# Shift and scale apart from the gate in two modulation blocks, bias added on TensorE

**Profiler page.** One profiled execution on the slowest core, in us unless ns is written; L12 is line 12 of the kernel. 1 busy time (PEld: TensorE's weight loads), 2 busy tenths in 40 slices (PEclk: granted clock), 3 DMA queues, 4 the chain that ended last, 5 costly groups with the idle time before them and its releaser, 6 DMA issues.

```text
span 1987.1 us, 29604 instructions
## 1 busy us (share of the span) xinstructions
PE 1773.6 (89%) x12358; PEld 1276.6 (64%) x12358; DVE 933.6 (47%) x1361; ACT 644.6 (32%) x863; POOL 521.1 (26%) x373
## 2 busy tenths in 40 slices
PE   5889999899769999999999679889997979979998
PEld 1789997696434434444444257668886759857887
DVE  3367643866632112222222556554456765665553
ACT  1445445342202111111111244444434342224442
POOL 0068887500333445444444100000000002300000
PEclk9899999899879999999999889889998989989999
DMA  9545552055499998989979522155554500013452
GB/s 396 192 147 191 184 182 102 22 198 219 175 424 423 417 374 333 371 320 391 376 300 387 223 106 106 43 188 188 184 184 155 174 22 25 4 64 138 184 187 105
DMA packets 65225, 417.52 MB, mean 210 GB/s; under 512 B 20624, under 2 KB 20640, under 8 KB 24528
## 3 DMA queue, kind: packets, MB, share of 16 engines
q0 software_dynamic: 38064, 221.17, 27.8%
q1 hardware_dynamic: 26624, 192.95, 26.4%
q10 hardware_dynamic: 416, 1.66, 0.2%
HBM read 554.11 MB, written 2.10 MB: 280 GB/s over the span
## 4 chain that ended last, share of the span: by engine, by line
PE 74%; DVE 10%; DMA 9%; ACT 3%; issue 3%; POOL 1%; SPq 0%; DVEq 0%; ACTq 0%; POOLq 0%
PE ps L1044 12%; PE ps L803 10%; PE ps L804 10%; PE ps L805 10%; PE ps L1063 6%; PE ps L840 4%; PE ps L839 4%; PE ps L841 4%; DMA ring<-in_weights 3%; PE ps L1077 3%; PE ps L1379 2%; DMA ring<-in_moe_gu,arena 1%; PE ps L1030 1%; PE ps L857 1%; DMA arena<-in_moe_dn,arena 1%
## 5 line engine op out<-in xcount | busy, mean ns | idle before, releaser
L804 PE MATMUL ps<-ring_lo,arena_r 128*128 128x512 f32 x888 | 355.5, 400 | 0.0
L1044 PE MATMUL ps<-arena 128*32 128x512 f32 (+2 forms) x832 | 245.1, 604 | 9.9 <-DMA spare<-in_moe_gu,arena 4.0
L841 PE MATMUL ps<-arena_r,ring_lo 128*128 128x256 f32 x768 | 217.5, 283 | 0.0
L803 PE MATMUL ps<-arena_r 128*128 128x512 f32 x528 | 211.3, 400 | 6.6 <-DVE arena_r L2055 6.6
L805 PE MATMUL ps<-arena_r 128*128 128x512 f32 x528 | 207.6, 393 | 0.0
L1044 PE MATMUL ps<-ring,arena 128*32 128x512 f32 (+2 forms) x560 | 202.3, 602 | 5.2 <-issue 2.2
L804 PEld LDWEIGHTS ps<-ring_lo,arena_r 128*128 128x128 f32 x888 | 171.5, 193 | 35.7
L2029 DVE TENSOR_TENSOR ring_lo<-ring,arena_r 128x2048 fp32r<-128x2048 f32 x66 | 150.7, 2292 | 77.7 <-ACT arena_r L1564 77.7
L1564 ACT ACTIVATE high<-ring 128x2048 fp32r<-128x2048 f32 x62 | 118.5, 1914 | 135.7 <-PE ps L839 69.6
L630 POOL TENSOR_TENSOR ring_lo<-ring,high 128x2048 fp32r<-128x2048 f32 x28 | 128.6, 4592 | 95.8 <-ACT high L1564 95.8
L839 PE MATMUL ps<-arena_r,high 128*128 128x256 f32 x512 | 144.4, 282 | 7.1 <-POOL ring_lo L630 6.2
(11 more groups left out here) (450 smaller groups left out, 3565.7 us busy)
## 6 DMA issues: line engine op xcount, KB each, us to landing
ring<-in_weights SPq DMA_DIRECT2D x183, 1024.0 KB, 4.8
arena<-in_b_ada POOLq DMA_DIRECT2D x2, 1536.0 KB, 13.4
arena<-in_ln POOLq DMA_DIRECT2D x2, 1024.0 KB, 7.7
arena<-in_lora POOLq DMA_DIRECT2D x1, 1152.0 KB, 5.5
arena<-in_x POOLq DMA_DIRECT2D x1, 1024.0 KB, 12.7
h_rows<-arena ACTq DMA_DIRECT2D x1, 1024.0 KB, 4.9
arena<-in_bands POOLq DMA_DIRECT2D x1, 1024.0 KB, 11.7
arena<-in_rw_kk_ka POOLq DMA_DIRECT2D x2, 512.0 KB, 7.5
```

The source lines that it names most:

```text
L803: head = pe.matmul(dst, hi, w, start=start, stop=False, skip_group_check=True)
L804: pe.matmul(dst, hi, rest, start=False, stop=False, skip_group_check=True)
L841: mm = pe.matmul(dst, rest, hi[:, k, :], start=False, stop=(k == count - 1))
L1044: mm = pe.matmul(pb("moe", mu("gu", i))[at, :], x_cols[:, k, at], gu_w[s % SETS][:, k * 512:(k + 1) * 512], start=(k == 0), stop=(k == KC ...
```

**Old kernel.**

| what | value |
|---|---|
| median of 3 runs | 1990.24 us (1988.3 to 1990.63) |
| profiled execution, own time | 1989.29 us |
| its span | 1987.1 us |
| mean granted TensorE clock | 0.946 |
| TensorE busy | 1773.6 us, 89% |
| VectorE, ScalarE, GpSimd busy | 933.6 us, 644.6 us, 521.1 us |
| bias transfers (2) | 1536 KB each, 13.4 us from issue to landing |
| DMA in the first 56 us | 0.98 of 16 engines, 399 GB/s |

**Reference program.**

```python
mod = jax.nn.silu(c) @ w_ada[l] + b_ada[l]          # c [1, 1024], w_ada [1024, 6144]
sh1, sc1, g1, sh2, sc2, g2 = jnp.split(mod[:, None, :], 6, axis=-1)
h = (layer_norm(x) * (1.0 + sc1) + sh1).astype(dtype)
mix = hybrid_mixer(h, w_in[l], ...)
x = (layer_norm(ALPHA * x + g1 * mix) * ln1_g[l] + ln1_b[l]).astype(dtype)
h = (layer_norm(x) * (1.0 + sc2) + sh2).astype(dtype)
ffn = moe_ffn(h, router_w[l], ...)
x = (layer_norm(ALPHA * x + g2 * ffn) * ln2_g[l] + ln2_b[l]).astype(dtype)
```

**Modification.** Each modulation stage keeps the 8 tiles of scale and shift, ordered scale, shift for the first 512 columns and then for the second. The gate's 4 tiles become stages of their own: gate1a and gate1b (2 tiles each) before and inside sc_out, gate2 (4 tiles) behind ada2. The bias is loaded once as 24 rows of 256 values and added by two small matmuls with a column of the identity into the partial sums. VectorE applies scale and shift to 512 columns at a time straight from PSUM, and the transposes are split into two halves.

```diff
-TILE_STAGES = [("ada1", 12), ("z", 8), ("xbc", 16), ("sc", 12), ("gates", 8), ("sc_out", 4), ("ssd_out", 8),
-               ("w_o", 4), ("ada2", 12), ("moe", 3), ("hy_in", 10), ("hy_out", 4),
+TILE_STAGES = [("ada1", 8), ("z", 8), ("xbc", 16), ("sc", 12), ("gates", 8), ("sc_out", 4), ("gate1a", 2), ("gate1b", 2),
+               ("ssd_out", 8),
+               ("w_o", 4), ("ada2", 8), ("gate2", 4), ("moe", 3), ("hy_in", 10), ("hy_out", 4),
...
+ADA_ROWS = {"ada1": 0, "gate1a": 8, "gate1b": 10, "ada2": 12, "gate2": 20}
...
+        def modulated(eng, stage, half):
+
+            was_read(eng, stage, 4 * half + 3)
...
+        ada_bias = buf(1)[0:24, D + 768:2 * D]
...
-            row(buf(5, 2)[:, 0:3 * D], a["b_ada"][:, 0:3 * D]).then_inc(sem("b_ada_in"), 16)
+            pool.dma_start(ada_bias, a["b_ada"]).then_inc(sem("b_ada_in"), 16)
+            modulated(pool, "ada1", 1)
...
+            def turn_half(stage, half):
+
+                for i in range(2 * half, 2 * half + 2):
+                    turn(stage, i, [h_tok[:, t, (2 * i + c) * P:(2 * i + c + 1) * P] for c in range(2) for t in range(NT)])
...
+            def partial(stage, u):
+
+                claim(pe, stage, 2 * u)
+                dst = pb(stage, 2 * u)
+                for k in range(KC):
+                    if k % 4 == 0:
+                        loaded(pe, stage, 2 * u + k // 4)
+                    group = slice(32 * (k % 4), 32 * (k % 4) + 32)
+                    mm = pe.matmul(dst[group, :], c_cols[:, k, :],
+                                   ring[:, slot(stage, 2 * u + k // 4), (k % 4) * 512:(k % 4 + 1) * 512],
+                                   start=(k < 4), stop=(k >= 4), skip_group_check=True)
+                    if k == 0:
+                        carry(mm)
+                    if k == 3:
+                        used(mm, stage, 2 * u)
+                        for half in range(2):
+                            r = ADA_ROWS[stage] + 2 * u + half
+                            pe.matmul(dst[32 * half:32 * half + 32, 256 * half:256 * half + 256],
+                                      ident[0:24, r:r + 1].to_broadcast([24, 32]), ada_bias, start=False, stop=False,
+                                      skip_group_check=True)
+                filled(mm, stage, 2 * u)
+                used_late(stage, 2 * u + 1)
+
+            def spread_sum(stage, u):
+                was_read(pe, stage, 2 * u)
+                small_product(stage, 2 * u + 1, pb(stage, 2 * u + 1), [(ones, ada_parts[:, u % 2, :])])
+
             def modulation(stage):
-
-                def spread_sum(u):
-                    was_read(pe, stage, 2 * u)
-                    small_product(stage, 2 * u + 1, pb(stage, 2 * u + 1), [(ones, ada_parts[:, u % 2, :])])
-
-                for u in range(6):
-                    claim(pe, stage, 2 * u)
-                    for k in range(KC):
-                        if k % 4 == 0:
-                            loaded(pe, stage, 2 * u + k // 4)
-                        group = slice(32 * (k % 4), 32 * (k % 4) + 32)
-                        mm = pe.matmul(pb(stage, 2 * u)[group, :], c_cols[:, k, :],
-                                       ring[:, slot(stage, 2 * u + k // 4), (k % 4) * 512:(k % 4 + 1) * 512],
-                                       start=(k < 4), stop=(k >= 4), skip_group_check=True)
-                        if k == 0:
-                            carry(mm)
-                        if k == 3:
-                            used(mm, stage, 2 * u)
-                    filled(mm, stage, 2 * u)
-                    used_late(stage, 2 * u + 1)
-                    if u:
-                        spread_sum(u - 1)
-                spread_sum(5)
+                partial(stage, 0)
+                for u in range(1, 4):
+                    partial(stage, u)
+                    spread_sum(stage, u - 1)
 
             pe.wait_ge(sem("c_cols"), 1)
             pe.wait_ge(sem("const_in"), 16)
+            pe.wait_ge(sem("b_ada_in"), 16)
             modulation("ada1")
-            pe.wait_ge(sem("h1_ready"), 1)
-            turn_all("h1T", h_tok, KC)
+            modulated(pe, "ada1", 0)
...
+            turn_half("h1T", 0)
+            spread_sum("ada1", 3)
+            modulated(pe, "ada1", 1)
+            turn_half("h1T", 1)
...
+            partial("gate1a", 0)
+            spread_sum("gate1a", 0)
             pe.wait_ge(sem("scv_lo"), 1)
             for n in range(4):
                 product_feat("sc_out", (scv_hi, scv_lo), 2 * n, n)
+                if n == 2:
+                    partial("gate1b", 0)
+            spread_sum("gate1b", 0)
...
             modulation("ada2")
-
-            pe.wait_ge(sem("h2_ready"), 1)
-            turn_all("h2T", h_tok, KC)
+            spread_sum("ada2", 3)
+            partial("gate2", 0)
+            modulated(pe, "ada2", 0)
+            turn_half("h2T", 0)
+            modulated(pe, "ada2", 1)
+            turn_half("h2T", 1)
+            partial("gate2", 1)
             all_read(pe, "h2T", 4)
             pe.wait_ge(sem("params1_in"), 80)
             stack("router", router_w, EXPERTS, (hT_hi, hT_lo))
+            spread_sum("gate2", 0)
+            spread_sum("gate2", 1)
...
-            round_ahead("z", -1, 8)
+            partial_sums("ada1", 0, 1, 2, 3)
+            round_tile("z", 0)
             hT_parts("h1T")
-            all_read(act, "ada1", 12)
+            round_tiles("z", 1, 2)
+            all_read(act, "ada1", 8)
...
+            partial_sums("gate1a", 0)
             root(16)
             round_tile("sc_out", 3)
-            for j in range(3):
-                round_tile("ssd_out", j, turn=True)
+            full(act, "gate1a", 1)
+            partial_sums("gate1b", 0)
+            round_tile("ssd_out", 0, turn=True)
             for i in range(8):
                 full(act, "yT", i)
                 for c in range(2):
                     fn(y_hi[:, 2 * i + c, :], pb("yT", i)[:, c * T:(c + 1) * T], ACT.Copy,
                        scale=sp_param("norm_w", 16)[:, 2 * i + c:2 * i + c + 1]).then_inc(sem("y_hi"), 1)
+            for j in (1, 2):
+                round_tile("ssd_out", j, turn=True)
...
-            round_tiles("moe", 0, 1)
-            act.wait_ge(sem("h2_ready"), 1)
+            modulated(act, "ada2", 1)
             act.dma_start(h2_rows.rearrange("(t p) n -> p t n", p=P), h_tok).then_inc(sem("h2_stored"), 16)
             hT_parts("h2T")
+            partial_sums("gate2", 0, 1)
+            round_tiles("moe", 0, 1)
+            stacked_sums("router")
             round_tile("moe", 2)
-            stacked_sums("router")
...
-            def modulation(stage, bias, name):
-
-                for u in range(6):
-                    if u == 4:
-                        step(ts(mod_scale, mod_scale, 1.0, None, A))
-                        step(tt(h_tok, h_tok, rows(mod_scale, NT), M))
-                        step(tt(h_tok, h_tok, rows(mod_shift, NT), A), name)
+            def modulation(stage):
+
+                for u in range(4):
+                    part = h_tok[:, :, u // 2 * 512:(u // 2 + 1) * 512]
                     full(dve, stage, 2 * u + 1)
-                    step.read(tt((mod_shift, mod_scale, mod_gate)[u // 2][:, (u % 2) * 512:(u % 2 + 1) * 512],
-                                 pb(stage, 2 * u + 1), bias[:, u * 512:(u + 1) * 512], A), stage, 2 * u + 1)
+                    mod = rows(pb(stage, 2 * u + 1), NT)
+                    if u % 2 == 0:
+                        step.read(stt(out=part, in0=mod, scalar=1.0, in1=part, op0=A, op1=M), stage, 2 * u + 1)
+                    else:
+                        step.read(tt(part, mod, part, A), stage, 2 * u + 1)
+
+            def mod_gate_half(stage, u, half):
+
+                full(dve, stage, 2 * u + 1)
+                step.read(dve.tensor_copy(mod_gate[:, half * 512:(half + 1) * 512], pb(stage, 2 * u + 1)),
+                          stage, 2 * u + 1)
...
+            mod_gate_half("gate1a", 0, 0)
...
-                if j in (3, 5):
-                    rest_of_tile("ssd_out", (j - 3) // 2)
+            mod_gate_half("gate1b", 0, 1)
+            rest_of_tile("ssd_out", 0)
...
-            rest_of_tile("ssd_out", 2)
+            rest_of_tiles("ssd_out", 1, 2)
...
-            dve.wait_ge(sem("b_ada_in"), 32)
-            modulation("ada2", buf(5, 2), "h2_ready")
+            modulation("ada2")
             hT_parts("h2T")
+            for u in range(2):
+                mod_gate_half("gate2", u, u)
...
+        m = b.reshape(2, 3, 2, 512)
+        return np.concatenate([part.reshape(-1, 256) for i in range(2)
+                               for part in (m[i, 1, 0], m[i, 0, 0], m[i, 1, 1], m[i, 0, 1], m[i, 2])], 0)
```

More of the change, by code:

```diff
@@ L61 @@
 R_BUFS = (3, 14)
-TILE_STAGES = [("ada1", 12), ("z", 8), ("xbc", 16), ("sc", 12), ("gates", 8), ("sc_out", 4), ("ssd_out", 8),
-               ("w_o", 4), ("ada2", 12), ("moe", 3), ("hy_in", 10), ("hy_out", 4),
```

(51 more changed lines are left out.)

**After the run.** Run time went down by 0.68%.

The changed kernel takes 1975.36 us (median of six, 1969.11 to 1982.57) against 1989.76 us before in the same comparison, a ratio of 0.9932 with a 95% interval of 0.9906 to 0.9958. In a second comparison it takes 1976.43 us against 1993.12 us, ratio 0.9929 (0.9907 to 0.9952).

What follows compares the result with a forecast made beforehand. TensorE is busy 89% of the span, so its idle stretches around the two modulations count. Start 17 us, less 3 for the first gate, plus 5 at the second modulation: 19 us less, 1971 us, between 1963 and 1979 us.

Steps and rivals of the forecast that it cites:

- the first product starts earlier: At the start, weight transfers set the pace; the first product comes near 38 to 39 us, 17 us earlier.
- The gate's four tiles: In the first modulation, four tiles of 2.5 us each leave the block, about 10 us.
- The bias broadcast and the parameter loads: At the start, the 1.5 MB broadcast leaves the queue, about 3.5 us; small parameter loads move behind it, about 1 us.
- The order behind the last tile: From the block's last matmul to the first product: about 9 us instead of 12.3 us.
- The first gate's price: Around sc_out: about 3 us; first half mostly fits 4.3 us idle before the product, second half costs roughly 3 us inside.
- The second modulation: Before the router: shift and scale in time, half-row passes, router 7 us earlier; gate behind it gives back 2, net 5 us.
- This arrives at the end: After the start: TensorE is full until the SSD stage, later stages follow their own chains, so the 17 us reach the end.
- The strongest way to be slower: At ssd_out and w_o: delayed tiles and late rounding starve TensorE, over 20 us lost, about 1995 us; slower overall 0.03.

**Why the prediction was right.**

Forecast were 1971 us, 19 us less, in a range of 1963 to 1979; measured were 1975.36 us, 14.4 us less, and 16.7 us less in a second comparison. The direction and the range held; not every step did.

**The main cause: the first product starts earlier. The step was right in size and in part wrong in its cause.** The prediction said that weight transfers pace the first modulation and that with four tiles and the broadcast bias gone from the queue, and a shorter way behind the last tile, the first product comes 17 us earlier. It came 17.0 us earlier in the profiled execution (38.68 instead of 55.67 us) and 14.2 us earlier in a second trace (41.46 us). This is the main cause of the measured gain. With the first gate's four tiles put back in front of the z tiles, all else as changed, the first product came at 47.40 us, and that splits the 17.0 us in three. The gate's four tiles are worth 8.7 us (forecast 10). The bias broadcast and the parameter loads are worth 4.7 us: the last of the twelve tiles was used at 38.68 instead of 43.35 us. With 1.5 MB of unused rows and the parameter loads put back into the queue of the changed kernel the first product came at 42.98 us, 4.3 us later, which agrees (forecast 4.5). The order behind the last tile is worth 3.6 us, since the first product then followed 8.7 instead of 12.3 us behind that tile (forecast 3.3). The prediction's own terms add up to 17.8 and not 17 us, and 1.5 MB at 400 GB/s are 3.9 and not 3.5 us.

Before, transfers did set the pace: TensorE waited for the eighth tile 1.41 us and for the twelfth 1.33 us. In the changed kernel they no longer do: the last matmuls of the block start at 29.58 us without a wait for their tile. TensorE starts late (15.70 us, the bias rows land behind x) and at half clock, where the eight matmuls of a tile take 1.93 us instead of 1.06 us. The gate's 8.7 us are therefore mostly TensorE's own work, 7.2 us for four tiles, and only 1.2 us of waiting for their transfer. With four idle products ahead of the bias wait the full clock was there at the first tile, the eighth tile was waited for again, and the first product came at 36.57 us. With the bias rows merely loaded first it came at 40.96 us: the clock rose only at 30.7 us, and two tiles took TensorE 6.7 us where they take 3.6 us at full clock. The Trainium skill, page "TensorE: Matmul & The Clock Gate", section "What's actually happening", has the clock set by how busy TensorE has been recently, half or full; the traces agree, the eight matmuls take 1.93 us or 1.06 us and nothing steady between.

**The first gate's price was mis-sized, because its first half ran at half clock.** The prediction gave it 3 us: the first half mostly hidden in the 4.3 us that TensorE idled before sc_out, the second half 3 us inside it. The stretch from the sc_out operand to behind w_o grew from 94.63 to 100.03 us in one trace and to 100.04 in the other, 5.4 us; with the gate moved back to the start it took 93.57 us, so 6.5 us by that. The second half costs 3.4 us (its matmuls with bias from 384.64 to 387.18 us, and its spread sum at 392.95 us), near the forecast. The first half was not hidden: it starts behind the SSD stage, waits for ScalarE's copy and for 2.08 us of spread sum at half clock, and the product starts 1.8 us late. At full clock it was hidden: in the one trace in which the clock did not fall there (that of the kernel with the bias rows loaded first), the spread sum took 1.13 us, the product was not late, and the whole stretch took 95.90 us, 1.3 us more than before. In the six traces that have the gate at this place the stretch takes 95.90 to 101.46 us, so its price is 1.3 to 6.8 us against the one trace before, which is itself at half clock for 11.5 us of the stretch. Two further differences nearly cancel and are not the gate's: ssd_out takes 1.6 us more, as its second tile is rounded only behind the transposes and TensorE waits 1.35 us for it at 407.67 us (with the gate moved away too), and w_o takes 1.5 us less, as TensorE was at half clock there for 3.4 us before.

**The second modulation came out as forecast, 5 us, by other terms, and that is in part luck.** From the reciprocal of the last norm to the first MAX8 of the routing 27.45 us became 22.54 and 22.52 us. The prediction credited eight tiles being there in time and halves applied from PSUM, with the router 7 us earlier and 2 us given back behind it. VectorE's part is right: the last pass ends 6.9 us behind the reciprocal instead of 10.9 us, and the router starts 6.4 us earlier against it. With the gate's matmuls put back in front of the transposes the stretch grew by 0.9 us only, so taking the gate away is worth about 1 us. Three terms were missing. ScalarE no longer rounds an expert tile before it copies the transposed activations: with the gate still in front of the transposes, the router followed 4.6 us behind their start instead of 6.8. The router's 32 matmuls took 3.67 us instead of 6.53 us: TensorE had stood idle for 4.86 us before them, now for 0.77 us, and the granted clock is 1.00 instead of 0.56 (below). And behind them 4.3 us, not 2, were given back, from the router's last matmul to the first MAX8 7.5 us instead of 3.2. There ScalarE rounds a weight tile whose transfer it waits for before it gets to the scores.

The window of the router's matmuls before, then after; PEclk is the third figure from the end:

```profile
core 0: us, PE busy (x) PEld busy (x) DVE busy (x) ACT busy (x) POOL busy (x), PEclk, DMA share, GB/s
519.40:526.00 6.60, 6.51 (x32) 3.85 (x32) 0.00 (x0) 0.06 (x1) 6.60 (x2) 0.56 0.00 0
```

```profile
497.60:501.40 3.80, 3.77 (x33) 2.82 (x34) 0.00 (x0) 3.77 (x3) 1.78 (x1) 1.00 1.00 400
```

```profile
503.67 1.91 ACT L1598 ACTIVATE twin_r<-ring 128x2048 fp32r<-128x2048 f32 x1 [1.94 <-DMA ring<-in_weights]
...
505.60 1.28 ACT L1828 ACT_TABLE_LOAD   x1
```

**"This arrives at the end" held on average, not in each execution.** At the routing the lead was 20.3 and 17.7 us. Behind the experts, in code that is the same, the span takes 863.2 us with 127 us at half clock, before and in one trace after, and 870.5 us with 148 us at half clock in the other. The lead of 15.6 us in the profiled execution is the sum 17.0 (start) + 2.7 (z to sc_out, where TensorE was at half clock for 15 us instead of 21, not forecast) - 5.4 (first gate) + 1.1 (behind w_o, not forecast) + 4.9 (second modulation) - 4.7 (behind the routing). The difference between forecast and measurement (19 against 14.4 to 16.7 us) is the gate's 2.4 us more, the start that depends on when the clock rises (0 or 2.8 us), and this spread, less the 3.8 us that were gained without being forecast. Why the part from the routing to the end of the experts varies between executions (592 to 601 us) stays open.

**The strongest way to be slower** was that the moved gate tiles and the late rounding starve TensorE for over 20 us at ssd_out. It starved there, for 1.35 us.

**What to carry to other kernels.**

Work that leaves the head of a program moves the limit: once transfers stop pacing it, look at what TensorE has done in the microseconds before, since here the head began on an idle TensorE and at half clock in every trace, and four idle products while it waited for its first operand brought the first product forward by 2.1 and 4.9 us, though the time of the whole program did not show it. Work moved into a "gap" is hidden only as far as its own chain (matmul, copy, spread sum) fits the gap at the clock that the gap has: here 5.4 us were paid where 3 were planned, and 1.3 us where the clock stayed full. Before a difference of a few us is put down to a change, cut both traces at common instructions and compare the stretches with unchanged code: here these differed by 7 us between two executions of one kernel.

**What the runs showed of the hardware.**

- At the start the PEclk column reads 1.00 in every window up to the moment at which the full clock is granted (21.5 us in the first trace of the changed kernel) although the matmuls take the time of half clock (1.93 us for eight, 1.06 us later): the trace's record of the clock begins only there, and the column shows 1.00 before it. At the head of a span the durations of equal rows are the clock to read.
- The moment at which the full clock is first granted differs between executions of the same program: 21.5 and 27.5 us, with TensorE starting at 15.70 and 15.72 us and working without a wait up to there in both. With TensorE busy from 8.28 us on it was 13.9 us; with TensorE started at 8.83 us but waiting now and then it was 30.7 us.
- Two small VectorE operations took longer beside GpSimd: the 128x128 addition of the router bias 1.31 us (0.29 us before) and a 128x16 addition 1.17 us (0.19 us before), while GpSimd ran its 4.5 us subtractions from 499.62 to 513.2 us; before, they ended at 526.7 us, ahead of both. The Trainium skill, page "SBUF — State Buffer", section "Who interferes with whom", states that a VectorE instruction with two SBUF inputs contends with a GpSimd instruction that reads SBUF; the rows agree. They show how long the wait is, too: both operations end within 0.2 us of the end of a GpSimd subtraction (508.77 us at 508.59, 513.25 us at 513.21). In the six other traces of the changed kernel and its variants the addition of the bias takes between 0.47 and 1.76 us, always until 0.2 us behind the end of such a subtraction. The 16 MAX8 between them, with one input, take 3.23 us beside GpSimd as they do without it.

```profile
507.46 1.31 DVE L2361 TENSOR_TENSOR arena<-arena 128x128 f32<-128x128 f32 x1 [3.45 <-ACT arena L1828]
...
512.08 1.17 DVE L2364 TENSOR_TENSOR arena<-arena 128x16 f32<-128x16 f32 x1
```

```profile
508.59 4.62 POOL L638 TENSOR_TENSOR ring_lo<-ring,twin_r 128x2048 fp32r<-128x2048 f32 x1
```
